# Sums of a head kept in PSUM, packed constants, a moved tile chain and earlier keys in a fused attention and retention block

**Profile.** The page is one execution under the profiler, slowest core; times in us unless marked ns, Lnnn a source line. Parts: engine busy times, 40 slices in busy tenths (PEclk is TensorE's granted clock), DMA queues, the critical chain, the costliest instruction groups (busy, mean ns, idle before and its releaser), DMA issues.

```text
span 2293.7 us, 56996 instructions; the slowest of 8 cores (2277.1 to 2293.7 us)
## 1 busy us (share of the span) xinstructions
PE 1995.6 (87%) x17970; PEld 984.3 (43%) x18240; DVE 1241.6 (54%) x3242; ACT 1497.2 (65%) x1958; POOL 600.8 (26%) x839
## 2 busy tenths in 40 slices
PE   3478798989989999999897889899898999999997
PEld 2134353545444444444453434344544444344343
DVE  2473757475654645535416575756556474463444
ACT  1133355666777878879862345566677787887995
POOL 0032414141321402303203242423223041230121
PEclk9789999999999999999979999999999999999998
DMA  8942424242422313313214342424233231320211
GB/s 196 213 102 70 113 64 120 54 117 57 97 75 72 82 43 82 88 22 90 75 15 100 83 108 76 121 63 108 67 90 90 49 94 48 82 71 24 63 41 76
DMA packets 249648, 189.24 MB, mean 83 GB/s; under 512 B 202896, under 2 KB 219408, under 8 KB 249360
## 3 DMA queue, kind: packets, MB, share of 16 engines
q1 hardware_dynamic: 242560, 164.56, 28.0%
q10 hardware_dynamic: 6800, 21.01, 4.3%
HBM read 95.34 MB, written 33.55 MB: 56 GB/s over the span
## 4 chain that ended last, share of the span: by engine, by line
PE 62%; DVE 11%; issue 10%; DMA 7%; ACT 6%; POOL 2%; SPq 1%; DVEq 1%; ACTq 0%; POOLq 0%
PE pb L653 30%; PE O L814 12%; PE sc L787 12%; PE pb L720 5%; ACT PT L938 4%; DMA VA<-w_in 2%; DMA RT<-rot 2%; DVE mm L1067 1%; DVE OO L1152 1%; DVE OO L1154 1%; DVE mixed L1184 1%; DMA y<-xd 1%; DMA uT<-xn 1%; DMA xd<-x 1%; DVE OO L1165 1%
## 5 line engine op out<-in xcount | busy, mean ns | idle before, releaser
L938 ACT ACTIVATE PT<-sc,B 128x1024 bf16<-128x1024 f32 x896 | 974.2, 1114 | 271.0 <-PE O L814 143.2
L653 PE MATMUL pb<-W,uT 128*128 128x512 bf16 x2892 | 768.1, 386 | 76.7 <-DVE mm L1067 34.0
L814 PE MATMUL O<-VA,PT 128*128 128x65 bf16 x8448 | 439.7, 196 | 79.4 <-DVE PT L1134 35.3
L814 PEld LDWEIGHTS O<-VA,PT 128*128 128x128 bf16 x8448 | 336.5, 99 | 318.3 <-issue 278.0
L787 PE MATMUL sc<-QS,K 64*128 64x512 bf16 (+1 forms) x1152 | 410.7, 379 | 41.5 <-ACT PT L938 37.0
L789 PE MATMUL sc<-QSW,K 64*128 64x512 bf16 (+1 forms) x1152 | 412.8, 381 | 0.0
L1208 POOL TENSOR_TENSOR rot<-mm 128x256 bf16<-128x256 f32 x128 | 93.5, 731 | 1189.5 <-DVE mm L1067 1189.5
L653 PEld LDWEIGHTS pb<-W,uT 128*128 128x128 bf16 x3072 | 256.6, 99 | 333.1 <-issue 137.4
L653 PE MATMUL pb<-WO,mixT 128*128 128x512 bf16 x964 | 254.1, 382 | 9.2 <-DVE mm L1067 5.2
L787 PEld LDWEIGHTS sc<-QS,K 64*128 64x128 bf16 x1152 | 95.5, 93 | 376.0 <-issue 366.6
L941 ACT ACTIVATE PT<-sc 128x1024 bf16<-128x1024 f32 x128 | 131.0, 1023 | 119.9 <-PE sc L789 98.3
(11 more groups left out here) (104 smaller groups left out, 2159.2 us busy)
## 6 DMA issues: line engine op xcount, KB each, us to landing
x_s<-x SPq DMA_DIRECT2D x62, 512.0 KB, 3.6
xd<-x SPq DMA_DIRECT2D x62, 512.0 KB, 3.5
y<-xd SPq DMA_DIRECT2D x61, 512.0 KB, 2.7
VA<-w_in ACTq DMA_DIRECT2D x32, 512.0 KB, 14.3
QSW<-QS SPq DMA_DIRECT2D x128, 64.0 KB, 2.0
cst<-cossin SPq DMA_DIRECT2D x64, 96.0 KB, 2.0
VA<-w_out ACTq DMA_DIRECT2D x8, 512.0 KB, 14.4
gfox<-x SPq DMA_DIRECT2D x4, 512.0 KB, 7.7
```

The source lines that it names most:

```text
L653: ins = e.matmul(out, lhsT=lhsT(kc), rhs=rhs(kc), start=(kc == 0), stop=(kc == 7))
L814: ins = e.matmul(O[:, c0:c0 + 65], lhsT=PT[:, n % 2, b * 512 + t * 128:b * 512 + (t + 1) * 128], rhs=VA[:, 2 * k + b, h, :], start=(begin ...
L938: e.activation(out=PT[:, n % 2, :], in_=sc[n % 2][:, :], func=AF.Exp, scale=0.125, bias=B[:, k, h:h + 1]).then_inc(expd, 1)
```

**Old kernel.**

| | before |
|---|---|
| median of 3 runs | 2299.66 us (2298.91 to 2299.97) |
| the profiled execution's own time | 2295.2 us |
| span of its slowest core (4) | 2293.7 us |
| spans of all cores | 2277.1 to 2293.7 us |
| mean granted TensorE clock, core 4 | 0.963 |
| TensorE matmuls busy | 1995.6 us, 87% |
| ScalarE busy | 1497.2 us, 65% |
| VectorE busy | 1241.6 us, 54% |
| GpSimd busy | 600.8 us, 26% |

**Computes.**

```python
# x (16, 4096, 1024) f32; 8 attention heads of 64, 4 retention heads of 128
u = rms_norm(x, pre_norm_gain)
proj = einsum('bsd,de->bse', u, w_in)                 # 1024 -> 4104
fq, fk, fv, fz, ff, rq, rk, rv, rz = split(proj)      # ff: 8 columns, all others 512
c = cumsum(log_sigmoid(ff + bias), axis=1)
logits = fq @ fk.T / 8 + c[t] - c[s]                  # causal
fox = softmax(logits) @ fv * silu(fz)
# retention: rotary on rq and rk, chunks of 64, decay in the chunk, a state across chunks
ret = group_norm(inner + cross) * silu(rz)
y = x + rms_norm(concat(fox, ret) @ w_out, post_norm_gain)
```

**Patch.** Four things, in one edit:

- **Sums of a head.** `ev` multiplies the sums of "off" in place in PSUM, and the diagonal steps add onto them there (no new start of the accumulation). `ea` no longer adds `O` to `OO`; it scales and copies out of `O`, and adds the part of `d1`.
- **Constants.** Six small loads become two (`pair`: identity and triangle in bf16; `pack`: triangle, decays, gain and bias in f32). They come after two x tiles instead of after one. The eight forget columns of `w_in` come as a packed array of 128x64, arranged on the host.
- **Tile chain.** Behind the last tile of a quarter the square, the mean and the norm of a coming x tile, and the next load of x, are put 14 us later on the imagined clock (`x3`).
- **Seam.** The new sequence's keys and the `cum` at the seam wait for two steps of a head instead of all of them, and the order of the fill there is another.

```diff
@@ order, behind("rz")
+            more = LAG["x3"] if g % 4 == 3 else 0.0          # x3 = 14.0
             if g + 5 < nseq * nt:
-                at(e + LAG["xs"], "xs", g + 5)
-                at(e + LAG["xm"], "xm", g + 5)
-                at(e + LAG["xn"], "xn", g + 5)
+                at(e + more + LAG["xs"], "xs", g + 5)
+                at(e + more + LAG["xm"], "xm", g + 5)
+                at(e + more + LAG["xn"], "xn", g + 5)
             if g + 6 < nseq * nt:
-                at(e + LAG["xl"], "xl", g + 6)
+                at(e + more + LAG["xl"], "xl", g + 6)
@@ part_b, for the first quarter of the second sequence
-            b = [("ff", gi), ("fk", gi, 0), ("fk", gi, 1), ("fk", gi, 2), ("fq", gi, 0), ("fq", gi, 1),
-                 ("fq", gi, 2), ("fk", gi, 3), ("cum", gi), ("fq", gi, 3), ("fv", 4 * gi), ("fv", 4 * gi + 1), ("fv", 4 * gi + 2),
-                 ("fv", 4 * gi + 3)]
+            b = [("ff", gi), ("fk", gi, 0), ("fk", gi, 1), ("fq", gi, 0), ("fq", gi, 1), ("fq", gi, 2), ("fk", gi, 2),
+                 ("fk", gi, 3), ("cum", gi), ("fv", 4 * gi), ("fv", 4 * gi + 1), ("fv", 4 * gi + 2), ("fv", 4 * gi + 3),
+                 ("fq", gi, 3)]
@@ run: which steps are put ahead of fk and cum at the seam
-                while steps and steps[0] <= last[(gi, min(7, 2 * f[2] + 2))]:
+                while steps and steps[0] <= first[(gi, min(7, 2 * f[2] + 2))] + 1:
...
-            if f[0] == "cum" and f[1] % nqs == 0:
-                while pend:
+            if f[0] == "cum" and f[1] % nqs == 0 and gi is not None:
+                while steps and steps[0] <= first[(gi, 7)] + 1:
+                    acc += cost_exp[STEPS[steps[0]][2]]
+                    sc(steps.pop(0))
+                while pend and pend[0][0] <= first[(gi, 7)] + 1:
                     pv()
@@ constants, on the sync queue
-    at(0.005, "c0")
+    at(0.015, "c0")
...
-                    e.dma_start(out=g1t[:, :], in_=g1t_d[:, :]).then_inc(c_g1, 16)
-                    e.dma_start(out=eye[:, :], in_=eye_d[:, :]).then_inc(c_eye, 16)
-                    e.dma_start(out=fbt[:, :], in_=bass.AP(tensor=fb_d.tensor, offset=0, ap=[[0, 128], [1, FOX_HEADS]])).then_inc(c_const, 16)
-                    e.dma_start(out=triu[:, :], in_=triu_d[:, :]).then_inc(c_const, 16)
-                    e.dma_start(out=tri[:, :], in_=tri_d[:, :]).then_inc(c_const, 16)
-                    e.dma_start(out=small[:, :], in_=small_d[:, :]).then_inc(c_const, 16)
+                    e.dma_start(out=pair[:, :], in_=pair_d[:, :]).then_inc(c_pair, 16)
+                    e.dma_start(out=pack[:, :], in_=pack_d[:, :]).then_inc(c_pack, 16)
...
-                        src = bass.AP(tensor=win_d.tensor, offset=SRC["ff"], ap=[[D_IN, 128], [128 * D_IN, 8], [1, 8]])
-                        e.dma_start(out=slot(j, 64).rearrange("p (a b) -> p a b", a=8), in_=src).then_inc(c_w[j % N_SLOT], 16)
+                        e.dma_start(out=slot(j, 64), in_=wff_d[:, :]).then_inc(c_w[j % N_SLOT], 16)
@@ TensorE, products with the values
-                    begin = k == 0 or kind == "d0"
-                    if begin:
-                        if kind == "d0" and gi % NQS > 0:
-                            e.wait_ge(evd, sum(8 for m in range(gi) if m % NQS > 0) + h + 1)
-                        elif 8 * gi + h > 0:
-                            e.wait_ge(addd, 8 * gi + h)
+                    begin = n == FIRST[(gi, h)]
+                    if begin and 8 * gi + h > 0:
+                        e.wait_ge(oud, 8 * gi + h)
+                    if kind == "d0" and not begin:
+                        e.wait_ge(evd, sum(8 for m in range(gi) if m % NQS > 0) + h + 1)
@@ ScalarE: cume and fke at the seam (fke is the same on VectorE)
-                        e.wait_ge(pvd, LAST[(gi - 1, 7)] + 1)
+                        e.wait_ge(pvd, FIRST[(gi - 1, 7)] + 2)
...
-                        scores_of(e, gi - 1, min(7, 2 * p + 2))
+                        first_scores_of(e, gi - 1, min(7, 2 * p + 2))   # scd >= 2 * (FIRST[(gi, h)] + 2)
@@ VectorE, ev
-                    if 8 * gi + h > 1:
-                        e.wait_ge(epd, 8 * gi + h - 1)
-                    e.tensor_scalar(out=OO[:, h % 2, :, :].rearrange("p a b -> p (a b)"), in0=O[:, 0:260],
-                                    scalar1=Fx[:, gi % 2, h:h + 1], scalar2=None, op0=ALU.mult).then_inc(evd, 1)
+                    e.tensor_scalar(out=O[:, 0:260], in0=O[:, 0:260], scalar1=Fx[:, gi % 2, h:h + 1], scalar2=None,
+                                    op0=ALU.mult).then_inc(evd, 1)
@@ VectorE, ea
                     e.wait_ge(pvd, LAST[(gi, h)] + 1)
-                    if gi % NQS > 0:
-                        e.wait_ge(evd, sum(8 for m in range(gi) if m % NQS > 0) + h + 1)
-                        e.tensor_tensor(out=o, in0=O[:, 0:260], in1=o, op=ALU.add).then_inc(o1d, 1)
-                        e.wait_ge(o1d, n + 1)
-                        e.scalar_tensor_tensor(out=o[:, 130:260], in0=o[:, 130:260], scalar=g,
-                                               in1=ap(Gx, 8 * (gi % 2) + h, 16, [0, 130]),
-                                               op0=ALU.mult, op1=ALU.mult).then_inc(o2d, 1)
-                    else:
...
-                    e.wait_ge(o2d, n + 1)
-                    e.tensor_tensor(out=o[:, 130:260], in0=O[:, 260:390], in1=o[:, 130:260], op=ALU.add).then_inc(addd, 1)
+                    if n > 1:
+                        e.wait_ge(epd, n - 1)
+                    e.wait_ge(wd, 6 * (gi + 1))
+                    e.tensor_scalar(out=o[:, 130:260], in0=O[:, 130:260], scalar1=g, scalar2=g,
+                                    op0=ALU.mult, op1=ALU.mult).then_inc(ogd, 1)
+                    e.tensor_copy(out=o[:, 0:130], in_=O[:, 0:130])
+                    e.wait_ge(ogd, n + 1)
+                    e.tensor_tensor(out=o[:, 130:260], in0=O[:, 260:390], in1=o[:, 130:260], op=ALU.add).then_inc(oud, 1)
```

More of the change, by code:

```diff
@@ L31 @@
 N_SLOT = 6
-LAG = {"ev": 0.1, "ea": 0.1, "mk": 0.8, "qsw": 0.2, "ffa": 0.1, "lf": 2.0, "cume": 0.05, "cumv": 1.5, "fke": 0.1, "fqe": 0.1, "qsw2": 1.2, "fve": 0.1, "fzt": 0.05, "fzg": 1.8, "rke": 0.7, "rkp": 2.7, "rqe": 0.1, "rqp": 1.5, "rt": 3.0, "kdp": 2.8, "cs": 1.8, "rve": 0.65, "rzt": 0.05, "rzg": 1.2, "xt": 0.1, "xs": 4.4, "xm": 5.3, "xn": 6.5, "xl": 7.4, "sd": 0.1, "gn1": 0.4, "gn2": 4.0, "sta": 0.7, "stc": 1.5, "osq": 0.05, "og": 1.2, "om": 1.0, "of": 2.8, "ys": 4.7, "xr": 6.21, "mt": 0.2, "ep": 0.3, "fzgate": 2.2, "ogate": 5.0}
+LAG = {"ev": 0.1, "ea": 0.1, "mk": 0.8, "qsw": 0.2, "ffa": 0.1, "lf": 2.0, "cume": 0.05, "cumv": 1.5, "fke": 0.1, "fqe": 0.1, "qsw2": 1.2, "fve": 0.1, "fzt": 0.05, "fzg": 1.8, "rke": 0.7, "rkp": 2.7, "rqe": 0.1, "rqp": 1.5, "rt": 3.0, "kdp": 2.8, "cs": 1.8, "rve": 0.65, "rzt": 0.05, "rzg": 1.2, "xt": 0.1, "xs": 4.4, "xm": 5.3, "xn": 6.5, "xl": 7.4, "x3": 14.0, "sd": 0.1, "gn1": 0.4, "gn2": 4.0, "sta": 0.7, "stc": 1.5, "osq": 0.05, "og": 1.2, "om": 1.0, "of": 2.8, "ys": 4.7, "xr": 6.21, "mt": 0.2, "ep": 0.3, "fzgate": 2.2, "ogate": 5.0}
 def make_consts(seq_len):
@@ L61, in make_consts @@
     small = np.concatenate([epsr, kdec, g128], axis=1).astype(np.float32)
-    return dict(tri=triu.astype(ml_dtypes.bfloat16), eye=np.eye(128, dtype=np.float32).astype(ml_dtypes.bfloat16), triu=triu, dT=dT.reshape(128, RET_HEADS * 128),
+    pair = np.concatenate([np.eye(128, dtype=np.float32), triu], axis=1).astype(ml_dtypes.bfloat16)
+    return dict(pair=np.ascontiguousarray(pair), triu=triu, dT=dT.reshape(128, RET_HEADS * 128),
                 small=np.ascontiguousarray(small), cossin=cossin)
@@ L375, in build_nc @@
     wout_d = nc.dram_tensor("w_out", [D_MODEL, D_MODEL], F32, kind="ExternalInput").ap()
-    g1t_d = nc.dram_tensor("g1t", [128, 8], F32, kind="ExternalInput").ap()
     g2_d = nc.dram_tensor("g2", [1, D_MODEL], F32, kind="ExternalInput").ap()
-    fb_d = nc.dram_tensor("fb", [1, FOX_HEADS], F32, kind="ExternalInput").ap()
-    tri_d = nc.dram_tensor("tri", [128, 128], BF16, kind="ExternalInput").ap()
-    triu_d = nc.dram_tensor("triu", [128, 128], F32, kind="ExternalInput").ap()
+    wff_d = nc.dram_tensor("w_ff", [128, 64], F32, kind="ExternalInput").ap()
+    pair_d = nc.dram_tensor("pair", [128, 256], BF16, kind="ExternalInput").ap()
+    pack_d = nc.dram_tensor("pack", [128, 156], F32, kind="ExternalInput").ap()
     dT_d = nc.dram_tensor("dT", [128, 512], F32, kind="ExternalInput").ap()
-    eye_d = nc.dram_tensor("eye", [128, 128], BF16, kind="ExternalInput").ap()
-    small_d = nc.dram_tensor("small", [128, 12], F32, kind="ExternalInput").ap()
     cs_d = nc.dram_tensor("cossin", [SEQL, 192], F32, kind="ExternalInput").ap()
@@ L462, in build_nc @@
         junk = sb("junk", [128, 512], BF16)
-        tri = sb("tri_s", [128, 128], BF16)
-        eye = sb("eye_s", [128, 128], BF16)
-        triu = sb("triu_s", [128, 128], F32)
+        pair = sb("pair_s", [128, 256], BF16)
+        eye = pair[:, 0:128]
+        pack = sb("pack_s", [128, 156], F32)
```

(66 more changed lines are left out.)

**Outcome.** Faster: a run takes 3.1% less time than it did.

| | before | after |
|---|---|---|
| median of 4 runs each | 2299.28 us | 2227.32 us |
| ratio of after to before, 95% interval | | 0.9685 (0.9669 to 0.9702) |
| the profiled execution's own time | 2295.2 us | 2225.82 us |
| spans of the 8 cores | 2277.1 to 2293.7 us | 2214.6 to 2224.3 us |
| mean granted clock, core 4 | 0.963 | 0.979 |

The kernel is faster by about 72 us. The median after includes one execution of 2448.06 us, in which the cores of one die had a granted clock near 0.81; the ratio leaves it out.

A forecast was written before the change was run, and what follows sets the result against it. It took TensorE as busy most of the run, held up briefly by the accumulator between heads, ScalarE's exponentials and, at the start, DMA. Gains of 9 + 11 + 5 + 3 = 28 us, less 3 us, gave 2275 us (range 2259 to 2291).

The forecast's parts named there:

- three of the four signs: All four parts of the change were forecast as gains: 9, 11, 5 and 3 us.
- the head merge: Between a head's last product and the next head's first: shorter serial VectorE work, about 9 us gained.
- The price of one handover: VectorE work between two heads: loses 426 ns, gains a 285 ns copy, one semaphore hop less; 0.2 us a head.
- How many handovers count: Of 112 heads (22 us), only those TensorE is seen waiting for surely count: 44 waits, 19.1 us; about 9 us.
- The tile chain: ScalarE's squares wait 25.2 us for the previous tile's transpose; 14 us later that wait is gone, little on path: 3 us.
- The seam: Between the sequences, near 1150 and 1175 us: bare attention steps mix with projections, 0.5 us on some 22 steps, 11 us.
- The start: First 12 us: filling the DMA engines' gap ahead of the x tiles gives back 5 of about 6 idle us.
- The discount: On the sum of 28 us: 3 us taken off, since a freed engine meets the next wait.

**Why the prediction missed.**

The prediction was 2275 us with a range of 2259 to 2291 us; the kernel takes 2227 us. It had the direction and three of the four signs, and a sum of 25 us where 72 came. The change has four parts: the sums of a head are kept in PSUM (the head merge), the new sequence's keys come earlier at the seam, the constants are packed, and the chain of a coming x tile is moved.

**The main cause of the outcome: the handover from one head to the next.** With the merge of the head's sums alone the kernel took 2257.1 us, 45 of the 72 us (ratio 0.9806, 0.9775 to 0.9837). The prediction gave it 9 us. Two steps failed.

- *The price of one handover.* It was put at 0.2 us, from the mean durations of the instructions and one hop (the time from one instruction to the next that waits on it). Durations are the wrong measure for VectorE instructions in a row. Where an instruction needs the one ahead, it starts 0.53 and 0.46 us behind it, later than the duration of that one (0.43 and 0.35 us). Where it doesn't, it starts 0.33 and 0.20 us behind, before that one (0.41 and 0.28 us) has ended. The handover, from the last product to the end of the final add, fell from 1.46 to 1.06 us. With the same lighter instructions, but each made to wait for the one ahead, it was 1.46 us again and the kernel took 2305.18 us (ratio 1.0005, 0.9975 to 1.0035). The lighter instructions and the accumulation carried on in PSUM thus give the kernel nothing that can be measured; the independence of the copy gives the gain.
- *How many handovers count.* The prediction counted only the 44 waits in which TensorE was seen waiting for the head's sums, 19.1 us together. But with the merge alone every head of a quarter became shorter, by 0.16 to 0.62 us; the 112 heads that have key blocks behind their quarter bring 38 of the 40 us by which the mean span of the cores fell, 0.34 us a head. ScalarE waits too: its next exponential needs the next head's first products done. At one head's end it idled 0.84 us before and 0.44 us after, where TensorE showed a wait of 0.27 us. That 0.40 us on all 112 heads gives 45 us, the measured gain, is in part luck, as the heads differ. With the merge alone the mean idle time before that exponential fell from 0.90 to 0.69 us a head, and TensorE's before the next head's first product from 0.26 to 0.08 us, whatever it waited for. Which of the two sets each head's time was not traced.

On the first point the Trainium skill, "VectorE: DVE Perf Modes", section "The DRAIN you can't avoid", reports a row of copies in which "the semaphore costs nothing extra here", and its section "Rules for kernel authors" says to reduce the number of operations and not the semaphores. This case's traces differ where an instruction waits on the one just ahead: 0.51 instead of 0.33 us from start to start, and 46 us on the kernel with the number of operations the same. The measurement decides. The Trainium skill, "VectorE: DVE Perf Modes", section "Two Vector instructions with no wait between them", says that a held instruction "starts only when every earlier Vector instruction has finished", and by its rule the copy is not held, as its operands start on the same partition as those of the scaling. The traces agree: the copy starts 0.33 us behind an instruction of 0.41 us.

**The tile chain.** The prediction gave it 3 us, as a wait for a transpose that was little on the path. With this part alone the kernel took 2281.59 us (ratio 0.9908, 0.9881 to 0.9934), about 21 us by the timing and 14.6 us by the mean span of the cores. The failed step is what the move was priced by: the wait stayed (25.2 to 20.6 us), but the square of the x tile, 1.06 us of ScalarE's own work, left a stretch of head 5 in which ScalarE ran without a gap. The ordinary quarters (1 to 6 and 9 to 14) gained 1.17 us each in that head and 0.9 us in all.

**The seam.** The prediction gave it 11 us: steps of attention with no projection beside them, run at half the clock, would mix with projections. The mechanism was right. With this part alone the kernel took 2280.79 us (ratio 0.9919, 0.9890 to 0.9949), and the quarter of the seam fell by 16 us, from 199.6 to 183.4 us. The size was somewhat low: 19 us (12 to 25) by the timing, 12.8 us by the mean span of the cores. The term took 0.5 us on 22 steps; the granted clock of the same stretch also rose from 0.50 and 0.57 to 1.00 (0.50 is the lower of TensorE's levels, 1.2 GHz, and 1.00 the upper, 2.4 GHz), so projections between these steps may have become shorter too. How the 16 us divide between the two was not tried.

**The start.** The prediction gave the packed constants a gain of 5 us, by filling the DMA engines' idle time. The gap was filled (busy shares of 0.60 and 0.96 instead of 0.37 and 0.67 in the two halves of the first 12 us), and no time came of it. With this part alone the kernel was 5 us slower, ratio 1.0021 (0.9999 to 1.0043), so at the edge of what can be told from none. The failed step is that idle time of the DMA engines was taken for time on the path. In the first 30 us the DMA moved 6.2 MB before (five windows of 6 us at 102, 155, 214, 321 and 239 GB/s) and 6.3 MB after (120, 188, 175, 242 and 326 GB/s). The second of the four x tiles landed 10 us earlier, but the third and fourth took 18.9 and 20.1 us beside the weights instead of 10.8 and 11.4 us, and the first projections started at 31.6 us in both. Then the weights fell behind: from 40 to 80 us the DMA moved 207 and 217 GB/s before and 186 and 199 GB/s after, 0.8 MB less, with the engines equally busy. The first score came some 4 us later. Why the same busy time moved fewer bytes stays open.

**The discount.** 3 us were taken off for the next wait that a freed engine meets. Whether the parts overlap is not settled. By the ratios the parts alone give 45, 21, 19 and -5 us, 80 us in all, where the whole gave 72; by the mean spans of single executions they give 40.3, 14.6, 12.8 and -4.2 us, 63.5 us in all, where the whole gave 67.1. Both differences are within the scatter of the runs.

**What to carry to other kernels.**

Price a short chain that hands over a buffer from start to start, not by summing durations, and ask of each instruction in it whether it needs the one ahead: here one independent instruction between two dependent ones took 0.4 us off each handover and 45 us off the kernel. Do not count the places by the waits of the busiest engine alone. Here TensorE was seen waiting in 44 of them, and the gain came in every head, as ScalarE waited for the same buffer at one remove. Where an engine that others wait for runs without a gap, moving 1 us of its work to a stretch with gaps gave about that microsecond, and the wait that stood beside it had little to do with it. Before idle time of the DMA engines is counted as a gain, look which transfer ends the wait: here one of four x tiles landed 10 us earlier and no projection started earlier for it.

**What the runs showed of the hardware.**

- Two waits between VectorE instructions on 128x130 tiles cost 0.40 us, about 0.2 us each: from start to start 0.33 us without and 0.51 us with the wait behind a scaling of 0.41 us, and 0.20 and 0.40 us behind a copy of 0.28 to 0.29 us. With the wait the later instruction starts about 0.1 us behind the end of the earlier one; without it, about 0.1 us before that end.
- A scaling of 128x260 values out of PSUM takes 0.485 us into SBUF and 0.492 us back into PSUM (means of 112), so keeping the sums where they are cost 0.007 us a head on VectorE.
- In the first 12 us the DMA engines' share rose by half (0.37 and 0.67 to 0.60 and 0.96), while the bytes rose by only a fifth (102 and 155 to 120 and 188 GB/s), and by 30 us the kernels were level. From 40 to 60 us the share was the same (1.01 and 1.00), and 207 and 186 GB/s were moved. A higher or equal busy share does not say how many bytes go through.
